# Reordering the softmax stage of a hybrid decoder step: decode sums on four column strips, heads in two halves, gate products moved

## The chip, the cores and the metric

The program runs on the 8 cores of one Trainium2 chip. Every core has a TensorE (PE, matrix products into PSUM), a VectorE (DVE), a ScalarE (ACT), a GpSimd (POOL), and SyncE (SP), whose queue issues nearly all transfers. The engines run their own instruction lists and meet at semaphores. The metric is device time in microseconds, that of the slowest core; lower is better.

## The reference

One layer takes 528 prompt tokens (16 learned meta tokens and 512) and 8 decode tokens with 4096 cached positions each, in 32 pages of 128:

```python
rq, rk, rv, rg, q, c, kr, gr, gm = mixer_inputs(h, pos, lp)   # x @ w_in, cut up
# decode attention, per page c (128 x 256), kr (128 x 32) of the cache
s = einsum('bqhd,bkhd->bhqk', q, rms_norm([c @ w_uk, kr])) * scale
p = exp(s - max)
acc = sum over pages of einsum('bhqk,bkr->bhqr', p, c)        # 8 heads x 256
lat = acc / sum(p);  o_mla = einsum('bhqr,rhd->bqhd', lat, w_uv)
# prompt attention: the same over the 528 prompt tokens, causal mask, softmax
r = (silu(rg) * rms_norm(o_ret)) @ w_ret_o                    # o_ret: retention
m = o_mla @ w_mla_o
h = h + (sigmoid(gr) * r + sigmoid(gm) * m) @ w_out
h = h + relu(rms_norm(h) @ w_up) ** 2 @ w_down
```

All data are float32.

## The kernel before

Each core computes 64 prompt tokens and one decode token (66 rows, `OWN`, with one helper row) against all 530 tokens, which it holds in five tiles (four of 128 and one of 18, `TILES`). There is no exchange between cores.

Weights come as a stream of tiles of 1 MB (`STREAM`): SP fetches tile g into one of four ring slots as soon as the tile that held the slot has been used, which is tile g-4 in the middle of the kernel. From the fifth branch tile on (`ring.late`) there are seven slots; the first of these fetches waits for the decode sums and for the decode row sums (`acc_step`, `l_new_done`), since three slots lie over buffers that are then free. A float32 weight product is done as three products of rounded parts: ScalarE rounds a tile (`split_hi`, L172, called `S`), VectorE takes the remainder (`split_lo`, L177, called `L`), and TensorE runs 12 products of 512 columns per tile (L416 to L418). Plain float32 products of softmax and latents are left to TensorE, which shows each of them as two records.

The order of the work is written out by hand. A list `WORK` goes through the 32 cache pages and the gate tiles 0 to 7, another, `SOFT`, through the softmax stage that the change is in:

```python
SOFT = [("scores", 0), ("rope", NGR - 1), ("scores", 1), ("gate", 8), ("scores", 2), ("gate", 9), ("new_max", 0), ("scores", 3), ("gate", 10),
        ("scores", 4), ("new_spread", 0), ("gate", 11)]
```

TensorE, ScalarE and VectorE each walk through it. `scores t` computes the prompt scores of token tile t for two halves f of the eight heads: two products with the latents and one with the rotary keys (L671, L672) into a pair of PSUM banks that every second tile shares; VectorE scales them into `scores` (L1330) and GpSimd adds the causal mask in place (L1561). After `scores 0` VectorE has the decode scores to finish (`rope` and a chain of root steps). `new_max` and `new_spread` find the decode maximum and spread it over the partitions. `gate n` is one weight tile; after it ScalarE and VectorE prepare the tile three later. When all is masked, VectorE takes the maximum over the five tiles in one reduction (L1362).

Behind the list TensorE has these steps: a quarter of the decode sums (`new_latent`, L700: 33 products, 128 positions x 8 heads against 128 x 256, all into the first 8 partitions of bank 7); the transposed maxima of the prompt (L710); another quarter; the transposed retention rows (L717); the spread maxima (L722); the rest of the decode sums; the prompt latents of both halves of the heads (L732), with the row sums (L737) between them; then the branch products `ret_out` and `mla_out`, with the head outputs (L761) after the first. VectorE subtracts the maxima (L1371), takes the remainder of the retention rows (L1376), sums (L1382), inverts (L1386) and scales (L1391); ScalarE takes the exponentials of both halves at once.

Of the kernel before, what the change touches and what calls it, by code (L numbers as in the profile page):

```python
# [22 lines left out]
F32 = mybir.dt.float32  # L23
# [42 lines left out]
def _layout(parts):  # L66
# [8 lines left out]
    ("gmix", KD), ("ident", P), ("ones", P), ("gffn", KD), ("gq", 2), ("gk", 2),  # L75
    ("cos", NT * 16), ("sin", NT * 16), ("kdecay", NT), ("gamma", RH), ("new_row", RH), ("value_row", 1),
    ("gqa", QL), ("gkva", KVL), ("mask", NT * OWN), ("qcos", DK // 2), ("qsin", DK // 2),
# [103 lines left out]
def program(nc, inputs, outputs):  # L181
# [100 lines left out]
    s_all, kr4, krope_t = p("page_scores", [P, NPG + 1, MH]), p("page_kr", [P, NPG]), p("page_krope_t", [P, PAGE])  # L282
    assert p.at <= k_end, (p.at, k_end)
# [23 lines left out]
    acc = Plan(nc, x_at + 2 * 4 * 4 * WQN + 4 * 2 * MH * OWN)("page_acc", [MH, KVL])  # L307
# [8 lines left out]
    def const(name, rows=P):  # L316
# [3 lines left out]
    ident, ones = const("ident"), const("ones")  # L320

# [38 lines left out]
    krp_sq, s_masked, stored, const_in, tables_in, table_in, query_in, uv_in, sn_stored = (sem(x) for x in (  # L360
        "krp_sq", "s_masked", "stored", "const_in", "tables_in", "table_in", "query_in", "uv_in", "sn_stored"))
# [31 lines left out]
    SOFT = [("scores", 0), ("rope", NGR - 1), ("scores", 1), ("gate", 8), ("scores", 2), ("gate", 9), ("new_max", 0), ("scores", 3), ("gate", 10),  # L393
            ("scores", 4), ("new_spread", 0), ("gate", 11)]

    def tensor(pe):
# [266 lines left out]
        def prompt_scores(t):  # L663
            t0, n = TILES[t]
            if t < 2:
                pe.wait_ge(k_free, NPG - 1 + t)
            for f in range(2):
                wait(pe, s_scaled, 2 * t + f - 3)
                to = pairs[t % 2][0:n, f, 0:HH * OWN]
                for r in range(2):  # L670
                    mm(to, c_t[:, r, t0:t0 + n], qa_t[:, r, HH * f:HH * f + HH, :].rearrange("p h i -> p (h i)"), start=(r == 0), stop=False)  # L671
                mm(to, kr_t[:, t0:t0 + n], qr_t[:, HH * f:HH * f + HH, :].rearrange("p h i -> p (h i)"), start=False, stop=True).then_inc(s_done, 1)  # L672

        for what, n in SOFT:
# [4 lines left out]
            elif what == "gate":  # L679
                gate(n)  # L680
            elif what == "new_max":

                pe.wait_ge(d_max, 1)
                pe.wait_ge(raw_done, NGR)
                turn(bank(6)[0:MH, 2 * P:3 * P], mx_d[:], ident).then_inc(d_turned, 1)
            else:
# [5 lines left out]
        def new_latent(first, last):  # L692
            for n in range(first, last):
                if n == NPG:
                    values = c_tok[:, 0, 0:KVL]
                else:
                    if n % GP == 0:
                        pe.wait_ge(cv_in[n // GP], 16)
                    values = page_values(n)
                done = mm(bank(7)[0:MH, 0:KVL], p_all[:, n, :], values, start=(n == 0), stop=(n == NPG), skip_group_check=True)  # L700
            return done

        pe.wait_ge(d_exp, 1)
        pe.wait_ge(sn_ready, RH)
        new_latent(0, NPG // 4)

        pe.wait_ge(sig_done, 6)
        pe.wait_ge(pmax, 1)
        for h in range(MH):
            last = turn(bank(4 + h // HH)[0:OWN, (h % HH) * P:(h % HH + 1) * P], mx[:, h * OWN:(h + 1) * OWN], ident)  # L710
        last.then_inc(pmax_turned, 1)
        new_latent(NPG // 4, NPG // 2)

        pe.wait_ge(ret_ready, RH)
        pe.wait_ge(s_scaled, 2 * NT)
        for k in range(KD):
            last = turn(bank(k // 4)[:, (k % 4) * OWN:(k % 4 + 1) * OWN],  # L717
                        o_tok[:, k // 2, (k % 2) * P:(k % 2 + 1) * P], ident[0:OWN, 0:OWN])
        last.then_inc(turned, 1)
        pe.wait_ge(pdiag, 1)  # L720
        for f in range(2):
            last = mm(bank(4 + f)[:, 0:HH * OWN], ones[0:OWN, :], mdiag[:, HH * f:HH * f + HH, :].rearrange("p h i -> p (h i)"), start=True, stop=True)  # L722
        last.then_inc(pspread, 1)
        new_latent(NPG // 2, NPG + 1).then_inc(acc_step, 1)


        pe.wait_ge(p_exp, 1)
        pe.wait_ge(part_lo, PARTS["xr"] + 2)
        for i in range(4):
            r, f = divmod(i, 2)  # L730
            for t, (t0, n) in enumerate(TILES):
                last = mm(bank(i)[:, 0:HH * OWN], c_tok[0:n, t, r * P:(r + 1) * P], scores[0:n, t, f, :], start=(t == 0), stop=(t == NT - 1))  # L732
            last.then_inc(lat_done, 1)
            if i == 1:
                pe.wait_ge(l_summed, 2)
                for f in range(2):
                    mm(bank(4 + f)[:, 0:HH * OWN], ones, l_part[:, f, :], start=True, stop=True).then_inc(l_done, 1)  # L737

                pe.wait_ge(acc_out, 1)
                for r in range(2):  # L740
                    mm(bank(6)[:, r * MH:(r + 1) * MH], acc[:, r * P:(r + 1) * P], ident[0:MH, 0:MH], start=True, stop=True, skip_group_check=True)
                pe.wait_ge(l_new_done, 1)
                mm(bank(6)[:, 2 * MH:3 * MH], ones, l_new[:], start=True, stop=True, skip_group_check=True).then_inc(fin_done, 1)

# [69 lines left out]
    def scalar(act):  # L814
# [185 lines left out]
        page_hi(0)  # L1000
        S(G["rv"] + RH + 2)
# [26 lines left out]
        act.wait_ge(turned, TURNED["ret"])  # L1028
        for f in range(2):
            copy(xr_hi[:, 4 * f:4 * f + 4, :].rearrange("p k i -> p (k i)"), bank(f)[:, 0:4 * OWN]).then_inc(part_hi, 1)  # L1030
        act.wait_ge(p_sub, 2)
        exp(scores[:].rearrange("p t f n -> p (t f n)"), scores[:].rearrange("p t f n -> p (t f n)")).then_inc(p_exp, 1)
        act.wait_ge(acc_step, 1)
        copy(acc[:], bank(7)[0:MH, 0:KVL]).then_inc(acc_out, 1)
# [55 lines left out]
    def vector(dve):  # L1090
# [235 lines left out]
        def prompt_scores(t):  # L1326
            t0, n = TILES[t]
            for f in range(2):
                dve.wait_ge(s_done, 2 * t + f + 1)
                V.tensor_tensor(scores[0:n, t, f, :].rearrange("p (h i) -> p h i", h=HH), pairs[t % 2][0:n, f, 0:HH * OWN].rearrange("p (h i) -> p h i", h=HH),  # L1330
                                wide(kn_y[0:n, t, HH * f:HH * f + HH], OWN), ALU.mult).then_inc(s_scaled, 1)

        for what, n in SOFT:
            if what == "scores":
                prompt_scores(n)
            elif what == "rope":
# [7 lines left out]
                dve.wait_ge(s_masked, 2)  # L1344
# [3 lines left out]
            elif what == "gate":  # L1348
                gate(n)
                L(G["rg"] + n + 3)  # L1350
# [5 lines left out]
            else:  # L1356
# [406 lines left out]
```

## Time and profile before

| | |
|---|---|
| median of 3 runs | 414.31 us (412.81 to 414.46) |
| the profiled execution, its own time | 416.51 us |
| its span, first to last instruction, slowest core (core 3) | 414.7 us |
| spans of the eight cores | 405.3 to 414.7 us |
| busy: PE, DVE, ACT, POOL | 386.1, 300.9, 227.1, 48.4 us |
| chain that ended last, by engine | PE 70%, DVE 13%, DMA 9% |

The profile is of one execution on its slowest core. "Busy" counts an engine's instructions from start to end; for TensorE the ends are modelled and overlap the next product, so the distance between two starts is the better price of a product. The chain that ended last is followed back from the last instruction to whatever released each step. A releaser is what ended an idle time, as semaphores show it.

### The profile page before, as it was taken

The numbers are of one execution on the slowest core, as the hardware profiler recorded it, in microseconds if no ns is written. First come the engines' busy times: TensorE is split into PE (matmuls) and PEld (weight loads), VectorE is DVE, ScalarE is ACT, GpSimd is POOL, SyncE is SP. The second block draws the span as 40 slices with busy tenths as digits, with TensorE's granted clock in tenths as the row PEclk, the third lists the DMA queues.
The fourth block names the chain that finished last, engine by engine and source line by source line (L and its number), as shares of the span: only waits on it lengthen the run. The fifth ranks groups of instructions, "written<-read, shape, count | busy, mean of one in ns | idle before, by whom it ended". The sixth has DMA issues, their size and how long they took to land.

```text
span 414.7 us, 5564 instructions; the slowest of 8 cores (405.3 to 414.7 us)
## 1 busy us (share of the span) xinstructions
PE 386.1 (93%) x2136; PEld 279.1 (67%) x2136; DVE 300.9 (73%) x401; ACT 227.1 (55%) x326; POOL 48.4 (12%) x60
## 2 busy tenths in 40 slices
PE   0899978997999899999999998999988999999996
PEld 0899964486899688878885544566544665666563
DVE  3640999989454867787777867657979988887873
ACT  2666457463345676656662362206557676676670
POOL 0001271460050600000001420000000000000000
PEclk9989999889998999999999999999899888898988
DMA  7999456293068893622220541266998999999920
GB/s 178 338 305 303 158 166 169 85 259 112 2 161 286 304 298 99 224 100 104 103 104 1 202 135 69 83 222 215 322 324 282 307 329 330 341 346 341 328 84 26
DMA packets 13965, 84.43 MB, mean 204 GB/s; under 512 B 2012, under 2 KB 2158, under 8 KB 5746
## 3 DMA queue, kind: packets, MB, share of 16 engines
q1 hardware_dynamic: 12786, 79.35, 58.3%
q0 software_dynamic: 1152, 4.72, 3.7%
q8 instruction: 17, 0.28, 0.3%
q14 instruction: 10, 0.08, 0.1%
HBM read 83.10 MB, written 0.95 MB: 203 GB/s over the span
## 4 chain that ended last, share of the span: by engine, by line
PE 70%; DVE 13%; DMA 9%; SPq 3%; issue 2%; ACT 2%; POOL 0%; ACTq 0%; DVEq 0%
PE pair L416 13%; PE pair L418 12%; PE pair L417 12%; DMA decay<-in_decay 7%; PE pair L403 4%; PE pair L405 3%; PE pair L404 3%; DVE ring_lo L177 3%; PE pair L700 3%; PE pair L732 2%; PE pair L490 2%; PE pair L671 2%; DMA ring_raw<-in_w_rg 2%; PE pair L605 1%; ACT ring_hi L172 1%
## 5 line engine op out<-in xcount | busy, mean ns | idle before, releaser
L177 DVE TENSOR_TENSOR ring_lo<-ring_raw,ring_hi 128x2048 fp32r<-128x2048 f32 (+2 forms) x68 | 152.9, 2252 | 47.8 <-ACT ring_hi L172 45.8
L172 ACT ACTIVATE ring_hi<-ring_raw 128x2048 fp32r<-128x2048 f32 (+2 forms) x68 | 126.3, 1858 | 66.7 <-PE pair L418 52.6
L403 PE MATMUL pair<-wq_hi,page_t_hi 128*128 128x260 f32 x128 | 38.1, 298 | 0.0
L405 PE MATMUL pair<-wq_lo,page_t_hi 128*128 128x260 f32 x128 | 36.2, 283 | 0.0
L404 PE MATMUL pair<-wq_hi,page_t_lo 128*128 128x260 f32 x128 | 36.2, 283 | 0.0
L1011 ACT ACTIVATE k_squares<-pair 128x512 f32<-128x512 f32 x32 | 19.1, 598 | 27.9 <-PE pair L405 21.4
L416 PE MATMUL pair<-ring_hi,own_x_hi 128*66 128x512 f32 (+1 forms) x64 | 25.8, 403 | 4.4 <-DVE ring_lo L177 4.4
L1313 DVE TENSOR_REDUCE page_ssq<-k_squares 128x8 f32<-128x512 f32 x32 | 21.8, 683 | 10.5 <-ACT k_squares L1011 10.5
L416 PE MATMUL pair<-ring_hi,h_t_hi 128*66 128x512 f32 x64 | 26.6, 415 | 2.1 <-DVE h_t_lo L1444 2.1
L416 PE MATMUL pair<-ring_hi,u_t_hi 128*66 128x512 f32 x64 | 27.1, 424 | 0.0
L417 PE MATMUL pair<-ring_hi,u_t_lo 128*66 128x512 f32 x64 | 27.1, 424 | 0.0
L418 PE MATMUL pair<-ring_lo,u_t_hi 128*66 128x512 f32 x64 | 27.1, 423 | 0.0
L418 PE MATMUL pair<-ring_lo,h_t_hi 128*66 128x512 f32 x64 | 26.2, 410 | 0.0
L417 PE MATMUL pair<-ring_hi,h_t_lo 128*66 128x512 f32 x64 | 26.2, 409 | 0.0
L417 PE MATMUL pair<-ring_hi,own_x_lo 128*66 128x512 f32 (+1 forms) x64 | 24.9, 389 | 0.0
L418 PE MATMUL pair<-ring_lo,own_x_hi 128*66 128x512 f32 (+1 forms) x64 | 24.8, 388 | 0.0
L403 PEld LDWEIGHTS pair<-wq_hi,page_t_hi 128*128 128x128 f32 x128 | 24.1, 189 | 0.7
L404 PEld LDWEIGHTS pair<-wq_hi,page_t_lo 128*128 128x128 f32 x128 | 24.2, 189 | 0.3
L405 PEld LDWEIGHTS pair<-wq_lo,page_t_hi 128*128 128x128 f32 x128 | 24.1, 188 | 0.0
L430 PE MATMUL pair<-ring_hi,x_hi 128*128 128x288 f32 (+1 forms) x40 | 13.1, 328 | 11.5 <-DVE x_lo L1108 11.5
L448 PE MATMUL pair<-x_lo,ring_hi 128*128 128x266 f32 (+1 forms) x64 | 18.6, 290 | 0.0
L447 PE MATMUL pair<-x_hi,ring_hi 128*128 128x266 f32 (+1 forms) x64 | 18.5, 290 | 0.0
(315 smaller groups left out, 824.8 us busy)
## 6 DMA issues: line engine op xcount, KB each, us to landing
ring_raw<-in_w_up SPq DMA_DIRECT2D x16, 1024.0 KB, 7.1
ring_raw<-in_w_down SPq DMA_DIRECT2D x16, 1024.0 KB, 7.7
ring_raw<-in_w_rv SPq DMA_DIRECT2D x4, 1024.0 KB, 6.9
ring_raw<-in_w_rg SPq DMA_DIRECT2D x4, 1024.0 KB, 7.4
ring_raw<-in_w_gr SPq DMA_DIRECT2D x4, 1024.0 KB, 6.4
ring_raw<-in_w_gm SPq DMA_DIRECT2D x4, 1024.0 KB, 5.0
ring_raw<-in_w_ro SPq DMA_DIRECT2D x4, 1024.0 KB, 5.0
ring_raw<-in_w_out SPq DMA_DIRECT2D x4, 1024.0 KB, 4.8
```

Source lines behind the costliest of these rows:

```text
L172: self.nc.scalar.activation(self.high[g % self.HI][:, 0:k * c], self.raw[self.slot[g]][:, 0:k * c], ACT.Copy).then_inc(self.hi_done, 1)
L177: self.nc.vector.tensor_tensor(self.low[self.slot[g]][:, 0:k * c], self.raw[self.slot[g]][:, 0:k * c], self.high[g % self.HI][:, 0:k * c]. ...
L403: mm(out, xh, wh, start=(n == 0), stop=False, skip_group_check=True)
L404: mm(out, xl, wh, start=False, stop=False, skip_group_check=True)
L405: last = mm(out, xh, wl, start=False, stop=(n == len(pairs_of) - 1), skip_group_check=True)
L416: mm(out, xh(k), wh[:, k, :], start=(first and k == 0), stop=False, skip_group_check=True)
L417: mm(out, xl(k), wh[:, k, :], start=False, stop=False, skip_group_check=True)
L418: end = mm(out, xh(k), wl[:, k, :], start=False, stop=(last and k == nk - 1), skip_group_check=True)
L447: mm(out, ring.hi(g)[:, k, heads], xh, start=(i == 0 and k == 0), stop=False, skip_group_check=True)
L448: mm(out, ring.hi(g)[:, k, heads], xl, start=False, stop=False, skip_group_check=True)
L1011: nc.scalar.activation(k2[n % 2][:].rearrange("p (f h) d -> p f (h d)", f=2), pairs[n % 2][:, :, 0:HH * ND], ACT.Square).then_inc(k_sq, 1)
L1313: V.tensor_reduce(ssq[:, n, :], k2[n % 2][:], AX.X, ALU.add).then_inc(k_red, 1)
```

## The change

- The decode sums of the four pages of a group go to partitions 0, 32, 64 and 96 of bank 7 (four column strips), each a sum of its own. All 33 products now come in one go. ScalarE copies 128 partitions out, and the transposing product adds the four strips with a 0/1 matrix `fold` in place of the identity.
- The causal mask is added on TensorE, by one product per score tile and half (a rounded identity with the rounded mask), and the ten GpSimd instructions go. For it ScalarE makes two rounded copies (`ident_r`, `mask_r`) after the first page.
- The maximum over the token tiles is taken as they come, by four instructions on VectorE.
- The decode maximum comes after score tile 3; the gates 8 to 11, which lay between the score tiles, are put at four places behind them; the retention rows are transposed behind the spread maxima.
- Maxima, subtraction, exponentials, row sums and latents are signalled by halves of the heads; the row sums use bank 7 for both.
- VectorE prepares the tiles after the last gates later: tile rg+11 behind the first row sum, rg+12 behind the second inversion, rg+13 and rg+14 behind the latents. ScalarE reads the head outputs before it rounds the next weight tile.

```diff
 CONST, NCONST = _layout([
...
+    ("fold", MH), ("cos", NT * 16), ...
...
-    SOFT = [("scores", 0), ("rope", NGR - 1), ("scores", 1), ("gate", 8), ("scores", 2), ("gate", 9), ("new_max", 0), ("scores", 3), ("gate", 10),
-            ("scores", 4), ("new_spread", 0), ("gate", 11)]
+    SOFT = [("scores", 0), ("rope", NGR - 1), ("scores", 1), ("scores", 2), ("scores", 3), ("new_max", 0), ("scores", 4), ("new_spread", 0),
+            ("gate", 8), ("max", 0), ("latent", 0), ("max_spread", 0), ("gate", 9), ("prompt_latent", 0), ("gate", 10), ("prompt_latent", 1), ("gate", 11)]
...
     # TensorE, prompt_scores
                     mm(to, c_t[:, r, t0:t0 + n], qa_t[...], start=(r == 0), stop=False)
+                mm(to.rearrange("p (h i) -> p h i", h=HH), ident_r[0:n, 0:n], mask_r[0:n, t, :].unsqueeze(1).to_broadcast([n, HH, OWN]), start=False, stop=False)
                 mm(to, kr_t[:, t0:t0 + n], qr_t[...], start=False, stop=True).then_inc(s_done, 1)
...
     # TensorE, new_latent
-                done = mm(bank(7)[0:MH, 0:KVL], p_all[:, n, :], values, start=(n == 0), stop=(n == NPG), skip_group_check=True)
+                strip = P // GP * (n % GP)
+                done = mm(bank(7)[strip:strip + MH, 0:KVL], p_all[:, n, :], values, start=(n < GP), stop=(n > NPG - GP), skip_group_check=True)
+        def prompt_latent(f):
+            pe.wait_ge(p_exp, f + 1)
+            for r in range(2):
+                for t, (t0, n) in enumerate(TILES):
+                    last = mm(bank(2 * f + r)[:, 0:HH * OWN], c_tok[0:n, t, r * P:(r + 1) * P], scores[0:n, t, f, :], start=(t == 0), stop=(t == NT - 1))
+                last.then_inc(lat_done, 1)
+                if r == 1 - f:
+                    pe.wait_ge(l_summed, f + 1)
+                    pe.wait_ge(acc_out, 1)
+                    wait(pe, l_inv, f)
+                    mm(bank(7)[:, 0:HH * OWN], ones, l_part[:, f, :], start=True, stop=True).then_inc(l_done, 1)
+            if f == 1:
+                for r in range(2):
+                    mm(bank(6)[:, r * MH:(r + 1) * MH], acc[:, r * P:(r + 1) * P], const("fold"), start=True, stop=True, skip_group_check=True)
...
     # TensorE, the steps of SOFT
+            elif what == "max":
+                pe.wait_ge(pmax, 1)
+                for f in range(2):
+                    for h in range(HH):
+                        last = turn(bank(2 + f)[0:OWN, h * P:(h + 1) * P], mx[:, (HH * f + h) * OWN:(HH * f + h + 1) * OWN], ident)
+                    last.then_inc(pmax_turned, 1)
+            elif what == "max_spread":
+                for f in range(2):
+                    pe.wait_ge(pdiag, f + 1)
+                    mm(bank(2 + f)[:, 0:HH * OWN], ones[0:OWN, :], mdiag[...], start=True, stop=True).then_inc(pspread, 1)
...
+            elif what == "latent":
+                pe.wait_ge(d_exp, 1)
+                pe.wait_ge(sn_ready, RH)
+                new_latent(0, NPG + 1).then_inc(acc_step, 1)
+            else:
+                if n == 0:
+                    pe.wait_ge(part_lo, PARTS["xr"] + 2)
+                prompt_latent(n)
...
     # ScalarE
         page_hi(0)
+        copy(ident_r[:], ident)
+        copy(mask_r[:].rearrange("p t i -> p (t i)"), const("mask"))
         S(G["rv"] + RH + 2)
...
+            elif what == "max_spread":
+                act.wait_ge(turned, TURNED["ret"])
+                for f in range(2):
+                    copy(xr_hi[...], bank(f)[:, 0:4 * OWN]).then_inc(part_hi, 1)
+                for f in range(2):
+                    act.wait_ge(p_sub, f + 1)
+                    exp(scores[:, :, f, :], scores[:, :, f, :]).then_inc(p_exp, 1)
+            elif what == "latent":
+                act.wait_ge(acc_step, 1)
+                copy(acc[:], bank(7)[:, 0:KVL]).then_inc(acc_out, 1)
-        act.wait_ge(ring.used, G["branch"] + 1)
-        S(G["branch"] + 3)
         act.wait_ge(ov_done, 1)
...
+        act.wait_ge(ring.used, G["branch"] + 1)
+        S(G["branch"] + 3)
...
     # VectorE, prompt_scores
+            if t > 0:
+                dve.wait_ge(s_scaled, 2 * t + 2)
+                wait(dve, mx_step, t - 1)
+                so_far = scores[:, 0] if t == 1 else mx[:].rearrange("p (f n) -> p f n", f=2)
+                V.tensor_tensor(mx[:].rearrange("p (f n) -> p f n", f=2), so_far, scores[:, t], ALU.max).then_inc(mx_step if t < NT - 1 else pmax, 1)
...
     # VectorE, the steps of SOFT
             elif what == "gate":
                 gate(n)
-                L(G["rg"] + n + 3)
...
-                dve.wait_ge(s_masked, 2 * NT)
-                dve.wait_ge(k_done, NPG)
-                V.tensor_reduce(mx[:], scores[:].rearrange("p t f n -> p (f n) t"), AX.X, ALU.max).then_inc(pmax, 1)
+            elif what == "prompt_latent":
+                if n == 0:
+                    dve.wait_ge(d_exp, 1)
+                    V.tensor_reduce(l_new[:], p_all[...], AX.X, ALU.add).then_inc(l_new_done, 1)
+                    dve.wait_ge(p_exp, 1)
+                    dve.wait_ge(p_sub, 2)
+                    l_sum(0)
+                    L(G["rg"] + 11)
+                else:
+                    dve.wait_ge(p_exp, 2)
+                    l_sum(1)
+                latents(n)      # wait l_done, invert, (f == 1: L(rg + 12)), scale two tiles
...
+        L(G["rg"] + 13, G["rg"] + 14)
...
     # GpSimd
-        for t, (t0, n) in enumerate(TILES):
-            for f in range(2):
-                pool.wait_ge(s_scaled, 2 * t + f + 1)
-                G_.tensor_tensor(part, part, const("mask", n)[...], ALU.add).then_inc(s_masked, 1)
...
+    put("fold", np.arange(P)[:, None] % (P // GP) == np.arange(MH))
```

## Rows read from the trace of the kernel before

**Rows 1.** Stretches of core 3: us, busy us (instructions) per engine, granted TensorE clock, DMA share, GB/s.

```profile
217.70:243.50 25.80, 25.80 (x104) 13.86 (x102) 19.04 (x32) 10.22 (x9) 7.43 (x8) 1.00 0.32 110
243.50:265.00 21.50, 20.34 (x100) 9.50 (x100) 17.20 (x15) 8.74 (x9) 1.36 (x2) 1.00 0.18 64
277.00:301.00 24.00, 24.00 (x108) 15.12 (x108) 17.97 (x20) 13.25 (x12) 0.00 (x0) 0.88 0.72 238
322.00:350.00 28.00, 28.00 (x119) 16.79 (x118) 24.23 (x16) 19.77 (x16) 0.00 (x0) 0.88 1.00 320
```

**Rows 2.** Chain of waits, 246 to 278 us: start, length, what.

```profile
246.30 4.72 DVE max_part_prompt L1362
252.20 3.55 PE pair L700 x16
255.75 0.64 PE pair L717 x8
257.33 7.43 PE pair L700 x34
```

**Rows 3.** Timeline of TensorE: start, length, tile and shapes, xcount, [idle before <-releaser].

```profile
208.06 0.28 PE L404 MATMUL pair<-wq_hi,page_t_lo 128*128 128x260 f32 x1
208.18 0.28 PE L405 MATMUL pair<-wq_lo,page_t_hi 128*128 128x260 f32 x1
...
217.68 1.05 PE L671 MATMUL pair<-q_absorbed,c_t 128*128 128x264 f32 x4
...
221.03 0.41 PE L642 MATMUL pair<-q_rope_block,page_krope_t 128*128 128x32 f32 x2
...
243.48 0.45 PE L416 MATMUL pair<-ring_hi,own_x_hi 128*66 128x512 f32 x1
...
246.38 3.62 PE L700 MATMUL pair<-page_group_x,p_pages 128*8 128x256 f32 x16
251.16 1.04 PE L710 MATMUL pair<-consts,max_part_prompt 128*66 128x128 f32 x8 [1.16 <-DVE max_part_prompt L1362]
...
277.01 0.45 PE L416 MATMUL pair<-ring_hi,ret_t_hi 128*66 128x512 f32 x1
...
284.42 0.40 PE L416 MATMUL pair<-ring_hi,mla_t_hi 128*66 128x512 f32 x1
```

**Rows 4.** Line 700, half of its instructions: min/median/max ns.

```profile
L700 PEld LDWEIGHTS pair<-page_group_y,p_pages x40: 85/90/90, 253.6 to 263.7; 128*8 128x8 f32 x40
```

**Rows 5.** Timeline of VectorE, same columns.

```profile
230.66 0.76 DVE L1330 TENSOR_TENSOR scores_t<-pair,k_rms 128x264 f32<-128x264 f32 x2
...
254.44 0.70 DVE L1368 TENSOR_TENSOR max_diag_prompt<-consts,max_prompt 66x528 f32<-66x528 f32 x1
257.37 2.97 DVE L1371 TENSOR_TENSOR scores_t<-scores_t,pair 128x1320 f32<-128x1320 f32 x2 [2.23 <-PE pair L722]
260.26 0.76 DVE L1376 TENSOR_TENSOR ret_t_lo<-pair,ret_t_hi 128x264 fp32r<-128x264 f32 x2
```

**Rows 6.** Timeline of ScalarE, VectorE and TensorE around the first pages, same columns.

```profile
138.13 0.39 ACT L815 ACTIVATE page_t_hi<-pair 128x256 fp32r<-128x256 f32 x1
138.59 1.92 ACT L172 ACTIVATE ring_hi<-ring_raw 128x2048 fp32r<-128x2048 f32 x1
...
140.53 2.48 DVE L177 TENSOR_TENSOR ring_lo<-ring_raw,ring_hi 128x2048 fp32r<-128x2048 f32 x1 [0.20 <-ACT ring_hi L172]
...
143.79 0.44 PE L605 MATMUL pair<-consts,page_group_x 128*128 128x128 f32 x2 [1.10 <-DVE page_t_lo L1266]
```

**Rows 7.** Weight transfers issued from 264 to 267 us: KB each, us to landing.

```profile
ring_raw<-in_w_ro SPq DMA_DIRECT2D x1, 1024.0 KB, 6.6
ring_raw<-in_w_mo SPq DMA_DIRECT2D x1, 1024.0 KB, 9.5
ring_raw<-in_w_out SPq DMA_DIRECT2D x1, 1024.0 KB, 11.8
```

**Rows 8.** DMA issues of the page: KB each, median us to landing.

```profile
ring_raw<-in_w_up SPq DMA_DIRECT2D x16, 1024.0 KB, 7.1
```

More of the change, by code:

```diff
@@ L671, in prompt_scores, with new_latent @@
                     mm(to, c_t[:, r, t0:t0 + n], qa_t[:, r, HH * f:HH * f + HH, :].rearrange("p h i -> p (h i)"), start=(r == 0), stop=False)
+                mm(to.rearrange("p (h i) -> p h i", h=HH), ident_r[0:n, 0:n], mask_r[0:n, t, :].unsqueeze(1).to_broadcast([n, HH, OWN]), start=False, stop=False)
                 mm(to, kr_t[:, t0:t0 + n], qr_t[:, HH * f:HH * f + HH, :].rearrange("p h i -> p (h i)"), start=False, stop=True).then_inc(s_done, 1)
+        def new_latent(first, last):
+            for n in range(first, last):
+                if n == NPG:
+                    values = c_tok[:, 0, 0:KVL]
+                else:
+                    if n % GP == 0:
+                        pe.wait_ge(cv_in[n // GP], 16)
+                    values = page_values(n)
+                strip = P // GP * (n % GP)
+                done = mm(bank(7)[strip:strip + MH, 0:KVL], p_all[:, n, :], values, start=(n < GP), stop=(n > NPG - GP), skip_group_check=True)
+            return done
+        def prompt_latent(f):
[12 more added lines that the diff above has]
+                    mm(bank(6)[:, r * MH:(r + 1) * MH], acc[:, r * P:(r + 1) * P], const("fold"), start=True, stop=True, skip_group_check=True)
+                pe.wait_ge(l_new_done, 1)
+                mm(bank(6)[:, 2 * MH:3 * MH], ones, l_new[:], start=True, stop=True, skip_group_check=True).then_inc(fin_done, 1)
         for what, n in SOFT:
@@ L685, in tensor @@
                 turn(bank(6)[0:MH, 2 * P:3 * P], mx_d[:], ident).then_inc(d_turned, 1)
-            else:
+            elif what == "new_spread":
                 pe.wait_ge(d_head, 2)
                 mm(bank(6)[:, 3 * P:3 * P + MH], ones[0:MH, :], mdiag_d[0:MH, :], start=True, stop=True).then_inc(d_spread, 1)
[L692 to L699, printed above, removed]
-                done = mm(bank(7)[0:MH, 0:KVL], p_all[:, n, :], values, start=(n == 0), stop=(n == NPG), skip_group_check=True)
-            return done
@@ L703, in tensor @@
[L703 to L718, printed above, removed]
@@ new lines, in tensor @@
+            elif what == "max":
+                pe.wait_ge(pmax, 1)
+                for f in range(2):
+                    for h in range(HH):
[4 more added lines that the diff above has]
+                    pe.wait_ge(pdiag, f + 1)
+                    mm(bank(2 + f)[:, 0:HH * OWN], ones[0:OWN, :], mdiag[:, HH * f:HH * f + HH, :].rearrange("p h i -> p (h i)"), start=True, stop=True).then_inc(pspread, 1)
+                pe.wait_ge(ret_ready, RH)
+                pe.wait_ge(s_scaled, 2 * NT)
+                for k in range(KD):
+                    last = turn(bank(k // 4)[:, (k % 4) * OWN:(k % 4 + 1) * OWN],
+                                o_tok[:, k // 2, (k % 2) * P:(k % 2 + 1) * P], ident[0:OWN, 0:OWN])
+                last.then_inc(turned, 1)
+            elif what == "latent":
[6 more added lines that the diff above has]
+                prompt_latent(n)
@@ L1555, in gpsimd @@
             G_.tensor_tensor(kr_page_sq[:, g % 2], page_keys(g), page_keys(g), ALU.mult).then_inc(krp_sq, 1)
-        for t, (t0, n) in enumerate(TILES):
-            for f in range(2):
-                pool.wait_ge(s_scaled, 2 * t + f + 1)
-                part = scores[0:n, t, f, :].rearrange("p (h i) -> p h i", h=HH)
-                G_.tensor_tensor(part, part, const("mask", n)[:, t * OWN:(t + 1) * OWN].unsqueeze(1).to_broadcast([n, HH, OWN]), ALU.add).then_inc(s_masked, 1)
     def sync(sp):
```

97 lines of the change are left out of this document (38 added, 59 removed).

## The prediction

> **What bounds the kernel now.** First the table of stretches for the slowest core. From the first prompt score (217.7 us) on, TensorE is busy 25.80 of 25.80 us, then 20.34 of 21.50, then without a gap to 301 [rows 1]. VectorE is at 19.0 and 17.2 us in the first two and GpSimd nearly idle. So the stage is bound by TensorE, and only two things shorten it: fewer or faster products, and the one gap. The chain of waits says the same and names the pieces: behind the VectorE maximum (4.72 us) come the decode sums in runs of 16 and 34 records, 3.55 and 7.43 us [rows 2]. The timeline shows the gap: 1.16 us before the transposed maxima, until that reduction ends [rows 3]. The branch products start at 277.01 us, so the stage takes 277.01 - 217.68 = 59.3 us [rows 3]. Behind it TensorE stays full, in the MLP 28.00 of 28.00 us with the DMA engines at a share of 1.00 [rows 1]. A gain in the stage reaches the end only if weights also come earlier; that is checked below.
>
> **The change, part by part.** *Decode sums on four strips.* 33 products are 66 records; 16 take 3.55 us, so 0.22 us each and 66 x 0.22 = 14.6 us [rows 2]. Each fills 8 of 128 columns. The new kernel sends neighbours to different strips. No row of before has two products at different output partitions, so the cost is bounded: 14.6 us if they still run one after another, 14.6 / 4 = 3.7 us if four always run together. Between them: small products whose length is not set by their columns start every 0.64 / 8 = 0.08 us [rows 2], and 66 of those make 5.3 us. I take 4.5 us, the middle of 3.7 and 5.3, as I expect the strips to run together: **-10.1 us**. The Trainium skill (TensorE: Matmul & The Clock Gate, Part 3: Packing small matmuls) reports 2.38 times the speed for three column tiles of another shape; no run here shows it yet, and an estimate by it, 14.6 / 2.38 = 6.1 us for at most three strips, would make this term -8.5.
>
> *Mask on TensorE.* Ten rounded products of 264 columns. A rounded product of 260 columns starts 0.12 us behind the one before [rows 3]: **+1.2 us**. The GpSimd adds go; GpSimd had nothing else to do, so that by itself gains nothing.
>
> *Maximum in four pieces.* The 4.72 us reduction becomes four operations of 528 elements, 0.70 us each by the nearest row [rows 5]. Three lie behind score tiles. The last ends about 1.2 us after the fifth score tile, and gate 8 (2.9 us, from its first product to the next step [rows 3]) now stands there as cover. So the gap goes: **-1.2 us**. Without that cover it would be a gap of 1.2 us again.
>
> *Gates out from between the scores.* What is late next is the fourth score tile. It writes the banks of the second, so VectorE must have scaled the second. VectorE does that at 230.66 us, 0.38 us per half, behind the root chain of the decode scores [rows 5]; that chain isn't touched. TensorE had gates 8 and 9 until then. Without them it has done three score tiles and the rope product at 217.68 + 3 x (3.35 + 0.24) + 0.24 = 228.7 us (3.35 us a tile by the two starts in [rows 3], 0.24 for the masks of a tile), and waits until 231.05 + 0.15: **+2.4 us**. Bounds: 0 if VectorE is early, 3 if the semaphore chain is slower.
>
> *Halves of the heads.* Subtraction 2.97 us and the remainder of the retention rows 0.76 us [rows 5] still stand between the spread maxima and the first latents. Their cover is the second spread product, the retention transposes and gate 9, 0.95 + 0.64 + 2.9 = 4.5 us against 3.7 and some 0.5 us of waits: cost nothing, but with only 0.3 us to spare. Gate 10 likewise covers the first inversion and the second row sum, gate 11 the second inversion and the preparation of the first branch tile. The head outputs, three tiles' work behind the stage as before, follow at the old distance (284.42 - 277.01 = 7.4 us [rows 3]).
>
> *Two rounded copies.* They stand on ScalarE before a weight tile (138.59 us) that VectorE waits for (0.20 us idle at 140.53), and behind that VectorE TensorE waits 1.10 us until 143.79 [rows 6]. There is no slack in this line. 128 and 330 columns against 0.39 us for 256 [rows 6] give 0.4 to 0.65 us: **+0.55 us**.
>
> *Weights come later.* A fetch waits for the tile four before. Gate 11 now ends with the stage, so the fourth branch tile is fetched only then, near 269.3 us, with three more right behind it in SP's queue. Three issued together landed 6.6, 9.5 and 11.8 us after issue, some 3 us apart [rows 7]; so the four land near 276, 279, 282, 285. Rounding one takes 1.92 + 2.48 us at most [rows 6], so the fourth branch product could start at 280.1; TensorE asks for it at 269.3 + 7.4 + 2.8 = 279.5. Late by 0.6, the next ones by 0.3 more: **+0.9 us** (bounds 0, and 7 if the four share the bandwidth and all land last). From there the stream arrives every 3.0 us, and TensorE needs 12 x 0.26 = 3.1 us a tile. In the MLP a fetch lands 7.1 us after issue [rows 8], far ahead of its use six tiles (19 us) on, so I cost the rest of the stream at nothing; if the bandwidth fell, each late tile would show.
>
> *Sum.* -10.1 + 1.2 - 1.2 + 2.4 + 0.55 + 0.9 = **-6.25 us** on the profiled execution: 416.51 - 6.25 = 410.3. The median of the runs stands 2.2 us below that execution, so 414.31 - 6.25 = **408.0 us**.
>
> **Rivals.** *The strips run one after another* (slower). Then the first term is 0 and the others stay: +1.2 - 1.2 + 2.4 + 0.55 + 0.9 = +3.85, 418.2 us. The change turns slower than before as soon as the 33 products take over 14.6 - 3.85 = 10.7 us. For it: no row shows two strips at once. Against: the products are in different columns and depend on nothing of each other. Chance 0.15.
>
> *Strips together, but weight loads not under other strips' products.* Four loads of 0.09 us [rows 4] and one product of 0.22 us for each four records: 16.5 x 0.58 = 9.6 us, 5.1 more than my term: 413.1 us. Against: today a record starts every 0.22 us with its load of 0.09 us inside [rows 2, 4], all in the same 128 rows. The Trainium skill (same page, Part 3) says that a load overlaps running products only where the row group differs; by that rule the loads would stand alone, and this trace speaks against it for one strip. Chance 0.10.
>
> *The late fetches take it back.* If the four fetches share the bandwidth, all land near 281 to 285 and the term of 0.9 becomes 7: 414.1 us, no change. Against: the three landings in a row [rows 7]. Chance 0.07.
>
> *Nothing becomes late.* No wait before the fourth score tile beyond 1 us, none in the branch, strips at 3.7 us: -10.9 + 1.2 - 1.2 + 1 + 0.5 = -9.4, 404.9 us. For it: VectorE no longer competes with GpSimd's adds. Chance 0.08.
>
> **How the numbers follow.** My case, 405.5 to 410.5 us, has 0.60. It is the likeliest, so 408.0. Leaving out the first rival, and the upper part of the second and third, the range 404.5 to 413.5 holds about 0.8. A change under 0.5% (412.2 to 416.4) is about what this measurement cannot tell from none. Faster: 0.60 + 0.08 + 0.03 of the second rival = 0.71. Same: 0.07 + 0.07 and 0.01 of the first = 0.15. Slower: 0.14.
>
> **What would show it.** In the profile of the changed kernel: the 66 records of the decode sums within 4 to 5.5 us, starting in close groups of four; an idle time of TensorE of about 2.4 us before the fourth score tile, released by the VectorE scaling; no gap before the transposed maxima; the two copies near 138.5 us and everything from the first pages on 0.5 us later; the first branch product near 269.9 (269.3 and the copies); ScalarE waiting for a transfer at the fourth branch tile, TensorE under 1.5 us late there; MLP tiles at the same distance as before. I'd be wrong if the decode sums kept their 14 us, if TensorE waited for VectorE at the first latents by more than 1 us, or if transfers held up the branch for several us. A lower granted clock in the branch and the MLP than now (0.88 [rows 1]) would take part of the gain back, and I have no row that would predict it.

## The result, and the profile after

The changed kernel is not faster but slightly slower: 419.04 us median of 5 runs (416.28 to 422.16) against 414.31 us (412.21 to 415.26) for the kernel before on the same chip. The ratio is 1.014, with a 95% interval of 1.008 to 1.020; it compares only executions that were not disturbed, in which cores 0 to 3 and cores 4 to 7 ran alike, and the profiled one (419.04 us) isn't among them, so it isn't the quotient of the two medians. It amounts to +5.8 us where 6.25 us less was forecast. The lower clock that the profile shows below isn't special to it: the cores' mean granted clocks are 0.953 to 0.996 in the other four executions and 0.951 to 0.983 in this one.

The first score starts anywhere between 212 and 222 us in the runs of this study, whatever the kernel, so spans are compared by stretches. First, from the list of the cores of the changed kernel, span and mean granted clock of four.

```profile
core 2: 404.9 us, clock 0.979
...
core 4: 404.1 us, clock 0.983
core 5: 417.2 us, clock 0.951
core 6: 416.4 us, clock 0.954
```

Cores 2 and 4 are 404 to 405 us long, the others 408.5 to 417.2. The stretches of core 5, the slowest, show where they part: us, then busy us (instructions) of TensorE, its weight loads, VectorE, ScalarE and GpSimd, the granted clock, DMA share and GB/s.

```profile
217.70:232.00 14.30, 14.30 (x80) 10.82 (x79) 11.07 (x24) 6.12 (x12) 0.00 (x0) 1.00 0.18 70
232.00:236.00 4.00, 2.35 (x9) 1.52 (x8) 3.72 (x10) 0.00 (x0) 0.00 (x0) 0.81 0.00 0
236.00:253.00 17.00, 17.00 (x40) 7.39 (x39) 5.59 (x13) 0.42 (x1) 0.00 (x0) 0.50 0.00 0
253.00:257.00 4.00, 4.00 (x37) 2.29 (x39) 1.58 (x3) 1.91 (x1) 0.00 (x0) 0.75 0.22 53
257.00:281.80 24.80, 24.76 (x145) 15.70 (x138) 20.04 (x20) 9.30 (x9) 0.00 (x0) 1.00 0.33 120
281.80:318.20 36.40, 31.50 (x149) 18.42 (x147) 28.86 (x26) 22.51 (x19) 0.00 (x0) 1.00 0.95 307
318.20:412.80 94.60, 92.11 (x417) 53.88 (x418) 80.10 (x53) 64.43 (x49) 0.00 (x0) 1.00 0.90 315
```

For 17 us TensorE is busy without a gap and the granted clock is 0.50, its lower level of 1.2 GHz. Core 2 has the same idle time and keeps the clock (the same columns, with its own bounds):

```profile
229.00:233.00 4.00, 2.34 (x12) 1.51 (x10) 3.73 (x10) 0.00 (x0) 0.00 (x0) 1.00 0.00 0
233.00:253.00 20.00, 19.95 (x143) 10.80 (x142) 12.14 (x23) 6.22 (x8) 0.00 (x0) 1.00 0.14 53
253.00:269.70 16.70, 16.70 (x72) 10.90 (x71) 14.84 (x13) 5.42 (x4) 0.00 (x0) 1.00 0.38 127
269.70:303.80 34.10, 31.38 (x149) 18.45 (x147) 28.66 (x26) 21.97 (x19) 0.00 (x0) 1.00 0.96 329
303.80:400.70 96.90, 92.87 (x418) 53.46 (x419) 80.09 (x53) 64.92 (x49) 0.00 (x0) 1.00 0.92 308
```

The timeline of core 5's TensorE names the place: start, length, line, tile, xcount, [idle before <-releaser].

```profile
232.87 0.71 PE L675 MATMUL pair<-q_rope_t,kr_t 32*128 32x264 f32 x2
235.23 2.13 PE L673 MATMUL pair<-q_absorbed,c_t 128*128 128x264 f32 x4 [1.65 <-DVE scores_t L1341]
236.78 0.80 PE L674 MATMUL pair<-mask_r,ident_r 128*128 128x264 f32 x1
237.51 1.24 PE L675 MATMUL pair<-q_rope_t,kr_t 32*128 32x264 f32 x2
238.68 2.13 PE L673 MATMUL pair<-q_absorbed,c_t 128*128 128x264 f32 x4
...
254.53 1.25 PE L727 MATMUL pair<-consts,max_part_prompt 128*66 128x128 f32 x8
255.72 1.48 PE L686 MATMUL pair<-page_group_x,p_pages 128*8 128x256 f32 x24
257.02 2.34 PE L686 MATMUL pair<-page_group_y,p_pages 128*8 128x256 f32 x40
259.18 0.59 PE L686 MATMUL pair<-c_tok,p_pages 128*8 128x256 f32 x2
259.70 1.16 PE L733 MATMUL pair<-max_diag_prompt,consts 66*128 66x264 f32 x4
```

TensorE waits 1.65 us before the fourth score tile, for VectorE's scaling of the second (1.65 to 1.67 us on all eight cores). On the six cores where the clock falls, the fall begins between 0.7 us before the end of this idle time and 2.0 us behind it. From there a half tile takes 238.68 - 235.23 = 3.45 us; on core 2 the same half takes 1.85. At the other end of the stage the decode sums are what was hoped for: 66 records in 259.70 - 255.72 = 3.98 us against 14.6 [rows 2]. There is no gap before the transposed maxima (L727) as there was in [rows 3].

From the first score to the first branch product the stage takes 58.2, 58.3, 50.5, 58.2, 50.5, 59.5, 58.3 and 56.7 us on cores 0 to 7; before, 59.3 or 59.4 on all (59.3 from [rows 3]). The time at half clock in the stage is 17.1, 17.1, 0, 17.1, 0, 20.5, 17.1 and 13.7 us.

The second place lies behind the stage. Of 94.60 us of MLP (from its first product to the start of its last one with `ring_hi`) TensorE is busy 92.11 on core 5, and of 96.90 busy 92.87 on core 2: it idles 2.5 and 4.0 us, at full clock; before, it idled 0.8 us on every core. The two longest pieces of core 5's chain of waits, and the page's DMA issues (KB each, median us to landing) with what was moved in 40 equal slices of the span, say for what.

```profile
289.30 14.17 DMA ring_raw<-in_w_out
...
377.16 15.00 DMA ring_raw<-in_w_down
```

```profile
GB/s 166 324 320 324 141 211 205 117 253 0 2 116 294 305 295 101 161 92 111 114 129 56 0 0 102 101 102 249 331 333 329 341 345 342 334 339 331 377 279 26
...
ring_raw<-in_w_up SPq DMA_DIRECT2D x16, 1024.0 KB, 13.4
ring_raw<-in_w_down SPq DMA_DIRECT2D x16, 1024.0 KB, 12.8
...
ring_raw<-in_w_out SPq DMA_DIRECT2D x4, 1024.0 KB, 15.1
```

In slices 29 to 37 of 40 (292 to 386 us, from inside the branch on) the transfers run at 329 to 345 GB/s without a pause, and a weight fetch lands 13 to 15 us after its issue, where an up tile took 7.1 [rows 8]. The tiles are not moved more slowly: one lands every 3.1 us (median over the MLP) on core 5, and every 3.1 us on core 7 before. But a fetch of an up tile finds on average 3.7 others issued and not yet landed; on core 7 before it found 1.8 and took 8.0 us (median). The list of waits of core 5 from 281 to 417 us (us in total, times, longest) has ScalarE waiting for transfers:

```profile
ACT ring_hi L172 <- DMA ring_raw<-in_w_down: 10.8, 11, 1.6
...
ACT ring_hi L172 <- DMA ring_raw<-in_w_up: 5.8, 7, 1.9
...
ACT ring_hi L172 <- DMA ring_raw<-in_w_out: 4.1, 3, 1.7
```

### The profile page after: what moved, and what is told of

Same layout as the page of the kernel before. It is cut to its first block and busy times, and to the rows that moved or that the text cites. A ratio compares the mean times of both kernels' runs of the same rounds, so it can differ in the third digit from the quotient of the medians.

```text
span 417.2 us, 5586 instructions; the slowest of 8 cores (404.1 to 417.2 us)
## 1 busy us (share of the span) xinstructions
PE 381.9 (92%) x2146; PEld 277.5 (67%) x2146; DVE 296.4 (71%) x405; ACT 226.4 (54%) x328; POOL 41.5 (10%) x50
## 3 DMA queue, kind: packets, MB, share of 16 engines
q0 software_dynamic: 1152, 4.72, 4.0%
## 5 line engine op out<-in xcount | busy, mean ns | idle before, releaser
L177 DVE TENSOR_TENSOR ring_lo<-ring_raw,ring_hi 128x2048 fp32r<-128x2048 f32 (+2 forms) x68 | 151.1, 2228 | 48.8 <-ACT ring_hi L172 48.2
L418 PE MATMUL pair<-ring_hi,own_x_hi 128*66 128x512 f32 (+1 forms) x64 | 27.6, 432 | 3.2 <-DVE ring_lo L177 3.2
L419 PE MATMUL pair<-ring_hi,own_x_lo 128*66 128x512 f32 (+1 forms) x64 | 26.5, 413 | 0.0
L420 PE MATMUL pair<-ring_lo,own_x_hi 128*66 128x512 f32 (+1 forms) x64 | 26.3, 412 | 0.0
L418 PE MATMUL pair<-ring_hi,u_t_hi 128*66 128x512 f32 x64 | 25.3, 396 | 0.6 <-DVE ring_lo L177 0.5
L420 PE MATMUL pair<-ring_lo,h_t_hi 128*66 128x512 f32 x64 | 25.2, 393 | 0.0
L419 PE MATMUL pair<-ring_hi,h_t_lo 128*66 128x512 f32 x64 | 25.2, 393 | 0.0
L419 PE MATMUL pair<-ring_hi,u_t_lo 128*66 128x512 f32 x64 | 25.1, 393 | 0.0
L420 PE MATMUL pair<-ring_lo,u_t_hi 128*66 128x512 f32 x64 | 25.1, 393 | 0.0
L538 PE MATMUL pair<-ret_weights_hi,x_tok_hi 128*128 128x328 f32 (+1 forms) x40 | 16.9, 422 | 2.4 <-DVE mixed_x_lo L1243 2.3
```

The lines of the kernel that those rows point to most:

```text
L177: self.nc.vector.tensor_tensor(self.low[self.slot[g]][:, 0:k * c], self.raw[self.slot[g]][:, 0:k * c], self.high[g % self.HI][:, 0:k * c]. ...
L418: mm(out, xh(k), wh[:, k, :], start=(first and k == 0), stop=False, skip_group_check=True)
L419: mm(out, xl(k), wh[:, k, :], start=False, stop=False, skip_group_check=True)
L420: end = mm(out, xh(k), wl[:, k, :], start=False, stop=(last and k == nk - 1), skip_group_check=True)
L538: mm(out, xh, a_hi[0:n, t, :], start=(t == 0), stop=False, skip_group_check=True)
```

## The experiments

Two causes are on the table: the idle time before the fourth score tile with the clock behind it, and the last gates, whose end releases the weight fetches. The table has every kernel's ratio to the kernel before on the same chip, and means over eight cores of the profiled execution, in us: the stage, the first branch product to the first MLP product, the MLP, and the time at half clock from the first score to the first product of the MLA tile.

```
kernel             median  ratio (95%)             stage  branch   MLP  half clock
before             414.31                           59.3    34.7  95.3     0
changed            419.04  1.014 (1.008 to 1.020)   56.3    36.5  95.7    12.8
e1_filler          409.68  0.995 (0.992 to 0.998)   51.2    36.4  94.3     0
e2_gate_earlier    405.19  0.981 (0.976 to 0.985)   50.5    34.9  92.0     1.7
e3_strips_only     411.77  1.001 (0.997 to 1.005)   58.2    33.1  92.4     9.8
e4_gates_behind    426.27  1.033 (1.028 to 1.038)   72.6    33.1  92.1    19.2
e5_fetch_held      418.37  1.017 (1.015 to 1.020)   59.3    36.6  94.4     0
e6_filler_f32      413.73  none                     51.0    36.0  94.3     0
e7_gates_early     402.35  0.977 (0.974 to 0.979)   48.7    34.2  92.1     0
```

The kernel before ran at 413.36 us beside e1 to e4 and at 411.57 beside e5 to e7. Its profiled execution took 416.51 us, 2 to 5 us more than those medians, and its MLP ran at a clock of 0.88 to 0.91 on cores 0 to 3 ([rows 1] has core 3) and 0.97 on the others, where it took 93.0 us. So its row reads some us high, in the MLP above all. The rows of e3 and e4 are the better measure, as their branch and MLP are the same work at a clock of 1.00.

**e1_filler** fills the idle time and touches nothing else: 20 rounded products into a bank that is free, their results unread.

```diff
+        def filler(n):
+            for i in range(n):
+                mm(bank(5)[:, 0:WQN], ident_r[:], wq_hi[:, i % 4, :], start=True, stop=True, ...)
...
                 prompt_scores(n)
+                if n == 2:
+                    filler(20)
```

> The changed kernel with 20 products that nobody reads (rounded, 260 columns, about 0.12 us each) on TensorE between the third and the fourth score tile, where it sat idle. Theory A (the idle time before the fourth score tile lets the granted clock fall to 0.50, which costs about 8 us on each core where it happens): the granted clock stays at 1.00 on all 8 cores in the stage, the stage from first score to first branch product takes about 51 us on each (58 to 59.5 on six cores of the changed kernel, 50.5 on the two whose clock held), and the time falls from 419 to about 410 us. Rival B (the clock falls for a reason of its own, idle time or not): six cores fall again, about 419 us. In both the transfers stay late: MLP 94 to 97 us, landing near 13 us after issue.

Measured: 409.68 us, ratio 0.995 (0.992 to 0.998). Two stretches of its core 5, of the same bounds as above:

```profile
232.00:236.00 4.00, 4.00 (x18) 1.68 (x18) 2.16 (x6) 0.00 (x0) 0.00 (x0) 1.00 0.00 0
236.00:253.00 17.00, 16.96 (x130) 9.88 (x129) 10.53 (x15) 8.47 (x10) 0.00 (x0) 1.00 0.31 102
```

The clock stays at 1.00 on all eight cores and the stage takes 51.2 us on each. In these 17 us TensorE gets through 130 instructions where the changed kernel got through 40. A core whose clock had fallen gains 5.5 to 8.3 us of stage; by the ratios the filling is worth 1.9%, some 8 us. Branch and MLP stay long, and fetches still land after 12.4 us (up tiles): that is the other cause, alone.

**e6_filler_f32** asks whether the idle time or the kind of products matters: plain float32 filling in place of rounded products.

```diff
+                mm(bank(5)[:, 0:HH * OWN], c_t[:, 0, 0:P], qa_t[:, 0, 0:HH, :]..., start=True, stop=True, ...)
...
+                if n == 2:
+                    filler(5)
```

> The changed kernel with 5 plain float32 products (the first product of a score tile again, two records each, unread) in the place where 20 rounded ones held the clock. The idle time before the fourth score tile goes, but the stretch gets no denser kind of product. If idle time is what lets the clock fall: the clock stays at 1.00 on all cores, stage about 51 us, about 410 us as with the rounded products. Rival (the clock falls since the stretch has only float32 products and no rounded ones of 512 columns): it falls on most cores, stage 58, 419 us.

Measured: its four runs lie too far apart for a ratio (408.71 to 438.28); the profiled one took 410.56 us, its stage 51.0 to 51.1 us on all cores at a clock of 1.00. The same two stretches, on its core 7:

```profile
232.00:236.00 4.00, 4.00 (x18) 2.98 (x18) 3.72 (x10) 0.00 (x0) 0.00 (x0) 1.00 0.00 0
236.00:253.00 17.00, 17.00 (x131) 9.24 (x130) 8.65 (x18) 2.72 (x3) 0.00 (x0) 1.00 0.19 63
```

Five plain products do what 20 rounded ones did. The kind of product isn't the cause.

**e4_gates_behind** is the converse: the kernel before, with nothing changed but the order of the work, the gates out from between the scores.

```diff
-    SOFT = [..., ("scores", 1), ("gate", 8), ("scores", 2), ("gate", 9), ("new_max", 0), ("scores", 3), ("gate", 10), ("scores", 4), ("new_spread", 0), ("gate", 11)]
+    SOFT = [..., ("scores", 1), ("scores", 2), ("scores", 3), ("new_max", 0), ("scores", 4), ("new_spread", 0), ("gate", 8), ("gate", 9), ("gate", 10), ("gate", 11)]
```

> The kernel before with gates 8 to 11 moved behind the score tiles and the decode spread, in one row, and nothing else. Theory A: TensorE idles about 2 us before the fourth score tile, the granted clock falls to 0.50 on most cores, the stage grows by 8 to 10 us, about 423 us. The fetches are not late (gate 11 ends before the decode sums), so the MLP stays at 93 to 97 us as before. Rival B: no fall, the gates cover the maximum instead, about 415 us.

Measured: 426.27 us, ratio 1.033 (1.028 to 1.038), the slowest of all. Its core 3, timeline of TensorE and two stretches:

```profile
230.06 0.71 PE L672 MATMUL pair<-q_rope_t,kr_t 32*128 32x264 f32 x2
233.66 2.13 PE L671 MATMUL pair<-q_absorbed,c_t 128*128 128x264 f32 x4 [2.90 <-DVE scores_t L1330]
...
236.89 2.13 PE L671 MATMUL pair<-q_absorbed,c_t 128*128 128x264 f32 x4
```

```profile
232.00:236.00 4.00, 2.34 (x5) 1.46 (x6) 2.56 (x8) 0.00 (x0) 2.31 (x4) 0.50 0.00 0
236.00:252.00 16.00, 16.00 (x36) 6.61 (x37) 7.40 (x8) 0.42 (x1) 3.10 (x5) 0.50 0.00 0
```

The idle time is 2.88 to 2.90 us on all cores, and the clock falls on all eight, for 17.1 to 23.9 us. The order alone, in a kernel without strips and without masks on TensorE, makes the fall. The stage grows by 13.3 us where 8 to 10 were expected, as other idle times open too: 1.1 to 1.3 us before gate 8 and, on seven cores, 1.0 to 1.9 us before the spread maxima. Its fetches aren't late (MLP 92.1 us): here the gates end ahead of the decode sums.

**e3_strips_only** puts the strips, and the fold of the four partial sums, into the kernel before.

```diff
-                done = mm(bank(7)[0:MH, 0:KVL], p_all[:, n, :], values, start=(n == 0), stop=(n == NPG), ...)
+                strip = P // GP * (n % GP)
+                done = mm(bank(7)[strip:strip + MH, 0:KVL], p_all[:, n, :], values, start=(n < GP), stop=(n > NPG - GP), ...)
```

> The kernel before with the decode sums on four strips (and the matrix that adds the strips) and nothing else. The 66 records take about 4 us in place of 14.6 in every theory. In this order they were the cover of the maximum and of the subtraction and exponentials, so gaps of about 3.7 and 3.4 us open, and only some 3 us are gained if the clock holds: about 411 us. Theory A: the granted clock falls after one of the gaps on some cores, and the time is 413 to 420. Rival B: no fall, 411.

Measured: ratio 1.001 (0.997 to 1.005), no change. Its core 5, timeline of TensorE:

```profile
249.31 1.05 PE L701 MATMUL pair<-page_group_x,p_pages 128*8 128x256 f32 x16
254.07 1.89 PE L711 MATMUL pair<-consts,max_part_prompt 128*66 128x128 f32 x8 [3.71 <-DVE max_part_prompt L1363]
255.89 1.04 PE L701 MATMUL pair<-page_group_x,p_pages 128*8 128x256 f32 x8
...
266.22 6.83 PE L733 MATMUL pair<-scores_t,c_tok 128*128 128x264 f32 x20 [2.34 <-ACT scores_t L1021]
```

The first 16 records are over in 1.05 us instead of 3.62 [rows 3], and the 1.16 us gap becomes one of 3.71: the sums were the cover of the 4.72 us maximum [rows 2]. Ahead of the latents there is another, 2.34 us here. The clock falls on all cores for 6.8 to 13.7 us. What the products gained came to about 1 us of stage. The clock fell, as theory A has it, but the time stays just under the 413 to 420 us that it gave. The strips pay only with something else under the maximum and the exponentials.

**e5_fetch_held** tests the second cause by itself: the kernel before, with the fetch of the fourth branch tile held back to the end of the latents.

```diff
             ...
+            if g == G["branch"] + 3:
+                sp.wait_ge(lat_done, 4)
```

> The kernel before; only SP holds the fetch of the fourth branch tile, and with it all later ones, until the last prompt latents are done, when the first branch product starts (277 us in the trace of before). That is where the changed kernel fetches it. Theory A, second part (late fetches alone cost time, since from there the transfers set the pace): landing rises from 7 us to 10 to 13 us after issue, branch to end grows by 2 to 5 us on every core, 416 to 419 us. Rival C (transfers stay hidden): within 1 us of before, 413 to 414.

Measured: 418.37 us, ratio 1.017 (1.015 to 1.020). The clock doesn't fall in the stage, which keeps its 59.3 us; the branch is 34.8 to 38.1 us long instead of 34.4 to 34.8, the MLP 94.0 to 95.4 us at a clock of 1.00. In the branch, idle times of 2.8 to 3.2 us are followed by 3.4 us at half clock on cores 1, 2 and 4, so there a part of the loss is the clock's; the slowest core, 6, has no fall. Against e3 and e4 (33.1, and 92.1 to 92.4) the means are longer by 3.5 us in the branch and 2.0 to 2.3 in the MLP. The waits of its slowest core, 6, from 281 to 417 us, same columns as above:

```profile
ACT ring_hi L172 <- DMA ring_raw<-in_w_down: 11.3, 10, 2.0
...
ACT ring_hi L172 <- DMA ring_raw<-in_w_out: 4.3, 4, 1.5
...
ACT ring_hi L172 <- DMA ring_raw<-in_w_up: 2.9, 4, 1.3
```

These are the waits of the changed kernel, for `in_w_down` and `in_w_out` in much the same sizes, for `in_w_up` half as long. One held fetch isn't made up: behind it in SP's queue the tiles are late up to the end of the MLP.

**e2_gate_earlier** moves each of the four gates forward in the changed kernel: gate 8 now stands ahead of the third score tile, so that the fourth asks for its banks later, and gate 11 ends ahead of the last latents.

```diff
-    SOFT = [..., ("scores", 1), ("scores", 2), ..., ("gate", 8), ("max", 0), ..., ("gate", 9), ("prompt_latent", 0), ("gate", 10), ("prompt_latent", 1), ("gate", 11)]
+    SOFT = [..., ("scores", 1), ("gate", 8), ("scores", 2), ..., ("gate", 9), ("max", 0), ..., ("gate", 10), ("prompt_latent", 0), ("gate", 11), ("prompt_latent", 1)]
```

> The changed kernel with each of the four gates one place earlier: gate 8 between the second and third score tile, gate 9 before the transposed maxima, gate 10 before the first latents, gate 11 between the halves. Theory A with its second part (the late gates make late fetches, and the end of the kernel is then set by the transfers): the clock holds, the stage takes 50 to 52 us, the fetches of the branch start 3 to 10 us earlier, the MLP takes 93 to 95 us, the time is about 406 us, 3 us under the kernel with filling products. Rival C (only the idle time matters, transfers don't set the end): the same time as the kernel with filling products, about 410. Rival B: about 419.

Measured: 405.19 us, ratio 0.981 (0.976 to 0.985). The stage takes 50.4 to 50.5 us, up tiles land after 8.4 us, and the MLP takes 91.4 to 93.0. On cores 1, 3, 4 and 7 an idle time of 0.95 us before the first branch product, for VectorE's rounding of the weight tile, is followed by some 3.4 us at half clock; on the other four the clock stays. Core 3, timeline of TensorE:

```profile
263.98 0.63 PE L418 MATMUL pair<-ring_hi,ret_t_hi 128*66 128x512 f32 x1 [0.95 <-DVE ring_lo L177]
...
267.40 0.42 PE L420 MATMUL pair<-ring_lo,ret_t_hi 128*66 128x512 f32 x1
```

**e7_gates_early** goes further: two gates back between the scores, one under the maxima, one under the subtraction, none among the latents, and VectorE's roundings moved accordingly.

```diff
-    SOFT = [..., ("scores", 1), ("scores", 2), ("scores", 3), ("new_max", 0), ("scores", 4), ("new_spread", 0), ("gate", 8), ...]
+    SOFT = [..., ("scores", 1), ("gate", 8), ("scores", 2), ("gate", 9), ("scores", 3), ("new_max", 0), ("scores", 4), ("new_spread", 0),
+            ("gate", 10), ("max", 0), ("latent", 0), ("max_spread", 0), ("gate", 11), ("prompt_latent", 0), ("prompt_latent", 1)]
```

> The changed kernel with the gates as early as their covers allow: 8 and 9 between the score tiles as before, 10 before the transposed maxima, 11 before the first latents; VectorE takes both row sums before the first inversion, the decode row sums behind the maxima, and prepares the weight tiles rg+11 and rg+12 earlier. Theory A: no idle time over 1 us and no fall of the clock in the stage, stage about 49 us, fetches of the branch 8 to 18 us earlier than in the changed kernel, MLP 91 to 93 us, about 402 us, 3 us under the kernel with each gate one place earlier. Rival C: the earlier fetches bring nothing beyond the stage, about 404.

Measured: 402.35 us, ratio 0.977 (0.974 to 0.979), the fastest of all, and by the ratios 3.7% under the changed kernel. Stretches of its core 5:

```profile
232.00:236.00 4.00, 4.00 (x18) 2.33 (x17) 2.81 (x7) 0.02 (x1) 0.00 (x0) 1.00 0.70 262
...
268.20:302.30 34.10, 31.38 (x149) 18.45 (x149) 30.80 (x31) 19.85 (x17) 0.00 (x0) 1.00 0.82 275
302.30:393.90 91.60, 90.73 (x417) 54.27 (x418) 80.11 (x53) 64.47 (x49) 0.00 (x0) 1.00 0.88 303
```

With gates 8 and 9 back between the scores, the next fetches run at 262 GB/s in the first of these stretches; in the changed kernel nothing was moved there. TensorE idles 0.9 us in the MLP instead of 2.5.

## Why the prediction was wrong, point by point

- *Decode sums on four strips, -10.1 us.* Right: 3.98 us for 4.5, so -10.6. The first 24 records come in 1.30 us, 0.054 us each where it was 0.22, a factor of 4.1: four start within 0.02 us, and the next four 0.22 us later. The rivals of strips in turn and of weight loads that stand alone both fall: with groups of four at the distance that single records had, no time is left for loads of 0.09 us alone. The Trainium skill (TensorE: Matmul & The Clock Gate, Part 3: Packing small matmuls) reports 2.38 for three column tiles of another shape and lets a load overlap only where the row group differs; the trace does better than the first, with four, and disagrees with the second, as all four strips here load the same 128 rows.
- *Mask on TensorE, +1.2 us, and the maximum in pieces, -1.2 us.* Right: a half tile takes 1.85 us at full clock, 0.14 more than the 1.71 in the timeline of before, and there is no gap before the transposed maxima.
- *Gates out from between the scores, +2.4 us.* This step failed. Its wait is where it was put, behind the same VectorE scaling, and shorter than forecast: 1.65 us. What was missing is that TensorE's clock falls with it. On six cores of eight 14 to 20 us then run at 0.50, and their stage takes 56.7 to 59.5 us where cores 2 and 4 take 50.5: the wait costs about 1.7 us plus 6 to 9. The prediction named a lower clock as a risk, but in the branch and the MLP, where it was 1.00 (but for 3.4 us in the branch of core 6); here it had no row with an idle time followed by a fall. e1 and e6 take the fall away by filling the idle time, e4 makes it in the kernel before by the order alone. The Trainium skill (same page, section Why this matters for your kernels) warns of idle gaps between bursts of products, of longer ones than this, as the clock then drops back; these runs agree that it drops, and show it with 1.65 us already.
- *Halves of the heads, nothing.* Right: 24.76 of 24.80 us busy from the sums to the branch on core 5.
- *Two rounded copies, +0.55 us.* Their length is right: ScalarE's timeline on core 2 has them at 139.51 and 139.71 us, the weight tile behind them at 140.08, 0.57 us after the first. That all behind them starts that much later isn't shown, as the first scores of the cores lie several us apart in every kernel.
- *Weights come later, +0.9, and the rest of the stream at nothing.* This step failed too. The four fetches behind gate 11 were thought late once; in fact the stream from there to the end then runs with no slack: the branch took 35.6 to 39.8 us on the six cores with the fall, up to 5 more than before (34.1 on cores 2 and 4), and the MLP's clock, better than in the kernel before, didn't pay: TensorE idled 2.2 to 4.1 us in it on the eight cores.

  The step had set the 19 us between a fetch's issue and its use against 7.1 us to landing, and left out the rounding in between, 1.92 + 2.48 us [rows 6]. It had also taken 3.1 us of products a tile, which is what the MLP needs at a clock of 0.88 (98.5 us for 32 tiles on core 3 before); at 1.00 it needs 2.9 (92.1 us in e4 and e7), while the stream delivers a tile every 3.0 to 3.1. So the slack was a stock laid up ahead of the MLP, which the stream uses up and never renews. On core 7 of the kernel before, whose MLP ran at 0.97, the first tile of the MLP landed 15.5 us ahead of its first product and the last one 5.8 us; on core 5 of the changed kernel it was 7.5 us for the first and from the middle on 4.4 to 6.2, and 4.4 is what the rounding takes.

  The rival of late fetches had a term of 7 and the wrong place: the loss isn't four landings at once but lies in the branch and the MLP. e5 shows this cause without the fall in the stage, +1.7% or 7 us; in the changed kernel it is worth less, as e1 has 2.2 us more of branch and 2.2 us more of MLP than e7. That the rival's size was near is chance.

Without both failed steps, e7 is what the strips bring: without their two terms the sum of the prediction is -6.25 - 2.4 - 0.9 = -9.55 us, and e7's 2.3% are 9.6. On cores 2 and 4, which kept the clock, the stage lost 8.8 us, where the terms of the stage (-10.1, +1.2, -1.2, +2.4) give 7.7.

Not settled: why two of eight cores kept the clock with the same idle time of 1.66 us. It isn't the core, as the shortest core of the five runs was core 4, 6, 5, 4 and 0. Nor is the size of every part: against the branch and the MLP of e3 and e4, the means of the changed kernel give -3.0 (stage) + 3.4 + 3.4 = +3.8 us of the +5.8 measured, and elsewhere too the stretches of the table and the medians agree only within some 3 us.

## What to carry to other kernels

When work is moved out of an order in which it was filling, price the wait it leaves twice: its own length, and half speed for the products behind it, as long as the trace has nothing that says otherwise. When the last use of a buffer moves to the end of a stage, follow every fetch that it releases to the end of the program, and ask whether the stream has rate left to catch up. A faster piece of work pays only if what it covered gets another cover: the strips alone brought nothing, and with the gates put back between the scores 2.3%.

## What the runs showed of the hardware

An idle time of 1.65 us of TensorE came with half clock for 14 to 20 us on six cores and with none on two; 2.9 us (e4) with a fall on all eight; 0.95 us (e2) with one of 3.4 us on four. The kernel before has 1.16 us [rows 3] with no fall, and 2.6 us in the branch of core 6 of e5 had none either. So the length of one idle time doesn't decide alone in these runs. Nor was the price always the same: the falls in the branch (e2, e5, core 6 of the changed kernel) were over after 3.4 us, those behind the third score tile lasted 14 to 20 us though TensorE was busy without a gap. Four column strips of one contraction over 128 rows run fully at once, 0.054 us a record, with weight loads of 0.09 us hidden under them. With three to four fetches ahead of it in the queue, at some 340 GB/s, a 1 MB tile lands 13 to 15 us after issue instead of 7.
